# Hybrid flow backbone: a gather moved behind the subtraction in one stage, and the last stage on two buffers instead of eight

**Profile.** One profiled execution on the slowest core, in us unless ns is written; L12 is line 12 of the kernel. 1 busy time (PEld: TensorE's weight loads), 2 busy tenths in 40 slices (PEclk: granted clock), 3 DMA queues, 4 the chain that ended last, 5 costly groups with the idle time before them and its releaser, 6 DMA issues. The chain is left out here.

```text
span 2939.4 us, 31495 instructions
## 1 busy us (share of the span) xinstructions
PE 2379.5 (81%) x10537; PEld 1751.7 (60%) x10538; DVE 1557.7 (53%) x2113; ACT 996.3 (34%) x1313; POOL 621.6 (21%) x601
## 2 busy tenths in 40 slices
PE   5399968888895449999996778995997827999991
PEld 0278845556563038888884566763665726888780
DVE  2245554344332245665563878974772236576755
ACT  1122134233332034554452321123652105455641
POOL 0233314452211200000000434211413331000002
PEclk9999969999997569999998898997998968999995
DMA  9311054465442957767653763337853346687846
GB/s 384 112 40 47 22 172 154 143 206 159 136 104 71 327 214 282 257 242 290 234 208 137 246 232 108 111 93 180 215 132 101 108 166 215 229 314 290 325 178 250
DMA packets 314886, 546.08 MB, mean 186 GB/s; under 512 B 113593, under 2 KB 158229, under 8 KB 308630
## 3 DMA queue, kind: packets, MB, share of 16 engines
q1 hardware_dynamic: 201794, 396.47, 39.5%
q0 software_dynamic: 26096, 85.62, 8.4%
q10 hardware_dynamic: 86884, 62.57, 6.9%
HBM read 432.75 MB, written 126.51 MB: 190 GB/s over the span
## 5 line engine op out<-in xcount | busy, mean ns | idle before, releaser
L2765 DVE TENSOR_TENSOR ex_gu_lo<-mw_gu,ex_gu_hi 128x2048 fp32r<-128x2048 f32 x128 | 287.3, 2287 | 79.8 <-ACT ex_gu_hi L2685 79.6
L2685 ACT ACTIVATE ex_gu_hi<-mw_gu 128x2048 fp32r<-128x2048 f32 x128 | 237.5, 1910 | 165.7 <-DVE ex_y L2812 159.1
L2660 POOL TENSOR_TENSOR ex_at<-ex_slots,ex_nil 128x1 int32<-128x1 int32 x53 | 19.0, 359 | 803.2 <-PE ex_ps_x L2837 798.2
L1794 PE MATMUL at_ps_o<-at_pT,at_v_one 128*128 128x512 f32 x336 | 179.9, 617 | 9.3 <-ACT at_total L1569 9.3
L2843 PE MATMUL ex_ps_g<-ex_gu_hi,ex_xT_hi 128*128 128x512 f32 x408 | 170.3, 417 | 8.7 <-issue 5.3
L2843 PE MATMUL ex_ps_y<-ex_d_hi,ex_hT_hi 128*128 128x512 f32 x408 | 166.1, 407 | 9.1 <-DVE ex_d_lo L2765 7.7
L2765 DVE TENSOR_TENSOR ex_d_lo<-mw_d,ex_d_hi 128x2048 fp32r<-128x2048 f32 x64 | 143.8, 2288 | 55.4 <-ACT ex_d_hi L2685 55.4
L1557 ACT ACTIVATE at_pT<-at_ps_s 128x512 f32<-128x512 f32 x168 | 99.6, 594 | 212.5 <-PE at_ps_s L1787 212.3
L2843 PE MATMUL ex_ps_g<-ex_gu_lo,ex_xT_hi 128*128 128x512 f32 x408 | 165.4, 405 | 0.0
L2843 PE MATMUL ex_ps_g<-ex_gu_hi,ex_xT_lo 128*128 128x512 f32 x408 | 165.2, 405 | 0.0
L2843 PE MATMUL ex_ps_y<-ex_d_lo,ex_hT_hi 128*128 128x512 f32 x408 | 161.4, 396 | 0.0
(11 more groups left out here) (489 smaller groups left out, 5752.9 us busy)
## 6 DMA issues: line engine op xcount, KB each, us to landing
mw_gu<-in_moe_w_gate SPq DMA_DIRECT2D x32, 2048.0 KB, 10.8
mw_gu<-in_moe_w_up SPq DMA_DIRECT2D x32, 2048.0 KB, 15.7
mw_d<-in_moe_w_down SPq DMA_DIRECT2D x32, 2048.0 KB, 7.7
y_d<-ex_y ACTq DMA_DIRECT2D x51, 512.0 KB
mod_mod_w<-in_ada_w SPq DMA_DIRECT2D x24, 1024.0 KB, 10.9
ro_mod_w<-in_ada_w SPq DMA_DIRECT2D x24, 1024.0 KB, 32.3
y_d<-at_zero POOLq DMA_DIRECT2D x36, 512.0 KB, 5.3
edge_d<-rows_d ACTq DMA_DIRECT2D x64, 160.0 KB, 2.8
```

The lines of the kernel that those rows point to most:

```text
L1794: nc.tensor.matmul(ps_o[:, :], v_one[:, kt, g:g + 2, :].rearrange("p a d -> p (a d)"), pT[u % 3][:, :], start=(u == plan.first[i, g]), sto ...
L2660: nc.gpsimd.tensor_tensor(at[:, :], slots[:, bass.ds(within(n, most), 1)], nil[:, :], ALU.add).then_inc(S["at_ready"], 1)
L2685: nc.scalar.activation(dst, src, ACT.Copy).then_inc(sem, 1)
L2765: sub = lambda dst, a, b, sem: nc.vector.tensor_tensor(dst, a, as_f32(b), ALU.subtract).then_inc(sem, 1)
```

**Starting point.**

| what | value |
|---|---|
| time, median of 3 runs | 2943.93 us (2941.15 to 2944.36) |
| the profiled execution: time, span | 2941.15 us, 2939.4 us |
| TensorE busy, share of the span | 81% |
| VectorE, ScalarE, GpSimd busy | 53%, 34%, 21% |
| `project_tiles`, from its first gather to the next phase | 1597.1 to 1758.0 us |
| in it, seven turns (1651.92 to 1743.28 us): TensorE busy | 89.75 of 91.36 us, granted clock 0.96 |
| in it, VectorE line 420, 128x1024, shortest and median | 1.283 and 3.258 us |
| in it, last store of the low part issued | 1753.28 us |
| last phase, first issue to the end of the span | 2888.7 to 2939.4 us |
| in it, last product of VectorE starts | 2935.66 us |

**Task.**

```python
# end of a layer's experts: two rows of y per token, weighted and added, then the gated residual
    return jnp.zeros_like(h).at[tok_s].add(y[dest] * gate_s[:, None])
# reference():
        x_lat = x_lat + g2 * f_lat                       # layer 0 and layer 1
        # layer 1, entry and convolution branch
        h_lat = rms_norm(x_lat, norm1_g[l]) * (1.0 + sc1) + sh1
            p_lat, p_ctx = h_lat @ w_in, h_ctx @ w_in
            d_lat = conformer_conv(p_lat[..., 3 * C_W:], d_dw[i], d_dw_b[i], d_ln_g[i], d_ln_b[i])
```

**Modification.** In `project_tiles` GpSimd's `gather(i + 2)` now stands behind `rest_lo(i)` instead of ahead of it, and the three small loads of `o.cols` stand behind the loop instead of in its turns 2 to 4. In `combine`, the eight buffers for x and the sixteen for y become two and four, used in turn, so that the load of tile i waits for the store of tile i-2 and its gather for the sum of tile i-2. The weighting of the first row moves from ScalarE to VectorE, and each operation and each store covers 1024 columns instead of two halves of 512.

```diff
@@ project_tiles, SyncE @@
-                    if 2 <= i < 5:
-                        sp.dma_start(o.cols[:, i - 2, :], (dw_b, ln_g, ln_b)[i - 2].rearrange("(c p) -> p c", p=P),
-                                     allow_slow_non_contiguous=True).then_inc(S["cols_in"], 16)
                 for p in range(2):
                     sp.wait_ge(ns.stored[p], 16 * NT // 2)
+                for j, src in enumerate((dw_b, ln_g, ln_b)):
+                    sp.dma_start(o.cols[:, j, :], src.rearrange("(c p) -> p c", p=P), allow_slow_non_contiguous=True
+                                 ).then_inc(S["cols_in"], 16)
                 sp.wait_ge(S["cols_in"], 48)
@@ project_tiles, GpSimd @@
                 for i in range(NT):
-                    if i + 2 < NT:
-                        ns.gather(pool, i + 2)
                     if i and i + 1 < NT:
                         ns.root(pool, i + 1)
                     ns.rest_lo(pool, i)
                     if i == 0:
                         ns.root(pool, 1)
+                    if i + 2 < NT:
+                        ns.gather(pool, i + 2)
@@ combine @@
-        x = [ph.sb(f"x{i}", [P, D]) for i in range(nt)]
-        y = [[ph.sb(f"y{j}{i}", [P, D]) for i in range(nt)] for j in range(2)]
+        x = [ph.sb(f"x{p}", [P, D]) for p in range(2)]
+        y = [[ph.sb(f"y{j}{p}", [P, D]) for p in range(2)] for j in range(2)]
...
-                for i in range(nt):
-                    sp.dma_start(x[i][:, :], k.x_d[i * P:(i + 1) * P, :]).then_inc(x_in[i], 16)
-                for i in range(nt):
-                    for half in range(2):
-                        c = slice(half * 512, (half + 1) * 512)
-                        sp.wait_ge(done, 2 * i + half + 1)
-                        sp.dma_start(k.out[0, i * P:(i + 1) * P, c], x[i][:, c]).then_inc(out, 16)
-                sp.wait_ge(out, 16 * 2 * nt)
+                for i in range(nt + 1):
+                    if i < nt:
+                        if i >= 2:
+                            sp.wait_ge(out[i % 2], 16 * (i // 2))
+                        sp.dma_start(x[i % 2][:, :], k.x_d[i * P:(i + 1) * P, :]).then_inc(x_in[i % 2], 16)
+                    if i:
+                        j = i - 1
+                        sp.wait_ge(done, j + 1)
+                        sp.dma_start(k.out[0, j * P:(j + 1) * P, :], x[j % 2][:, :]).then_inc(out[j % 2], 16)
+                for p in range(2):
+                    sp.wait_ge(out[p], 16 * (nt // 2))
...
-                        pool.indirect_dma_start(y[j][i][:, :], None, k.y_d,
-                                                bass.IndirectOffsetOnAxis(k.dest[:, j, i:i + 1], 0)).then_inc(y_in[j][i], 16)
-
-            @block.scalar
-            def _(act):
-                for i in range(nt):
-                    act.wait_ge(y_in[0][i], 16)
-                    nc.scalar.activation(y[0][i][:, :], y[0][i][:, :], ACT.Copy, scale=k.weight[:, 0, i:i + 1]).then_inc(weighed, 1)
+                        if i >= 2:
+                            pool.wait_ge(done, i - 1)
+                        pool.indirect_dma_start(y[j][i % 2][:, :], None, k.y_d,
+                                                bass.IndirectOffsetOnAxis(k.dest[:, j, i:i + 1], 0)).then_inc(y_in[j][i % 2], 16)
...
-                    for half in range(2):
-                        n, c = 2 * i + half + 1, slice(half * 512, (half + 1) * 512)
-                        a, b = y[0][i][:, c], y[1][i][:, c]
-                        dve.wait_ge(weighed, i + 1)
-                        dve.wait_ge(y_in[1][i], 16)
-                        nc.vector.scalar_tensor_tensor(b, b, k.weight[:, 1, i:i + 1], a, ALU.mult, ALU.add).then_inc(mixed, 1)
-                        dve.wait_ge(mixed, n)
-                        nc.vector.tensor_tensor(b, b, gate[:, c], ALU.mult).then_inc(gated, 1)
-                        dve.wait_ge(gated, n)
-                        dve.wait_ge(x_in[i], 16)
-                        nc.vector.tensor_tensor(x[i][:, c], x[i][:, c], b, ALU.add).then_inc(done, 1)
+                    p = i % 2
+                    a, b = y[0][p][:, :], y[1][p][:, :]
+                    dve.wait_ge(y_in[0][p], 16 * (i // 2 + 1))
+                    step(nc.vector.tensor_scalar(a, a, k.weight[:, 0, i:i + 1], None, ALU.mult))
+                    dve.wait_ge(y_in[1][p], 16 * (i // 2 + 1))
+                    step(nc.vector.scalar_tensor_tensor(b, b, k.weight[:, 1, i:i + 1], a, ALU.mult, ALU.add))
+                    step(nc.vector.tensor_tensor(b, b, gate[:, :], ALU.mult))
+                    dve.wait_ge(x_in[p], 16 * (i // 2 + 1))
+                    nc.vector.tensor_tensor(x[p][:, :], x[p][:, :], b, ALU.add).then_inc(done, 1)
```

More of the change, by code:

```diff
@@ L2897, in combine @@
         gate = ph.sb("gate", [P, D])
-        x = [ph.sb(f"x{i}", [P, D]) for i in range(nt)]
-        y = [[ph.sb(f"y{j}{i}", [P, D]) for i in range(nt)] for j in range(2)]
[L2900 to L2903, removed]
+        x = [ph.sb(f"x{p}", [P, D]) for p in range(2)]
+        y = [[ph.sb(f"y{j}{p}", [P, D]) for p in range(2)] for j in range(2)]
+        gate_in, chain_v = ph.sem("gate_in"), ph.sem("chain_v")
+        x_in = [ph.sem(f"x_in{p}") for p in range(2)]
+        y_in = [[ph.sem(f"y_in{j}{p}") for p in range(2)] for j in range(2)]
+        out = [ph.sem(f"out{p}") for p in range(2)]
+        done = ph.sem("done")
         with nc.Block() as block:
@@ L2931, in _ @@
+                        pool.indirect_dma_start(y[j][i % 2][:, :], None, k.y_d,
+                                                bass.IndirectOffsetOnAxis(k.dest[:, j, i:i + 1], 0)).then_inc(y_in[j][i % 2], 16)
             @block.vector
             def _(dve):
+                step = chain(dve, chain_v)
                 dve.wait_ge(gate_in, 16)
                 for i in range(nt):
-                    for half in range(2):
-                        n, c = 2 * i + half + 1, slice(half * 512, (half + 1) * 512)
-                        a, b = y[0][i][:, c], y[1][i][:, c]
-                        dve.wait_ge(weighed, i + 1)
-                        dve.wait_ge(y_in[1][i], 16)
-                        nc.vector.scalar_tensor_tensor(b, b, k.weight[:, 1, i:i + 1], a, ALU.mult, ALU.add).then_inc(mixed, 1)
-                        dve.wait_ge(mixed, n)
-                        nc.vector.tensor_tensor(b, b, gate[:, c], ALU.mult).then_inc(gated, 1)
-                        dve.wait_ge(gated, n)
-                        dve.wait_ge(x_in[i], 16)
-                        nc.vector.tensor_tensor(x[i][:, c], x[i][:, c], b, ALU.add).then_inc(done, 1)
+                    p = i % 2
[7 more added lines that the diff above has]
+                    nc.vector.tensor_tensor(x[p][:, :], x[p][:, :], b, ALU.add).then_inc(done, 1)
```

**Predicted.** It took a closed loop of late gather, sum, modulation and subtraction, no longer TensorE, to set the turn: 2944 + 62 (gathers) + 1.5 (small loads) + 5 (last phase), about 3012 us, range 2985 to 3032; chance of slower 0.95.

**After the run.** Change in run time: +2.7%.

| | time, us | against before, ratio (95% interval) |
|---|---|---|
| kernel before | 2942.54 median (2938.49 to 2944.36) | |
| kernel after | 3022.56 median (3020.98 to 3025.16) | 1.0274 (1.0257 to 1.0292) |

A forecast was written before the change was run, and what follows sets the result against it.

The forecast's parts named there:

- The free gather: Steady turns before the change: the gather lands about 6.5 us after issue, near 1689, is used at 1691.11, and costs nothing.
- The closed circle: Gather behind the subtraction: sum some 10.5 us late, delaying next subtraction and gather; +8 us a turn, about +6 for tile 2.
- The short VectorE row: VectorE's row, no longer overlapping the subtraction, takes 1.28 instead of 3.28 us, giving back 2 us a turn.
- TensorE's clock: Slower alternative: TensorE loses its clock in the new gaps and sets a turn of over 22 us, near 3035 us.
- Late gathers landing early: Strongest way to no slowdown: late gathers land within about 2 us, turn stays near 13 us, end near 2945 us.
- The small loads: Small loads, now last, land up to 4.7 us after an issue that follows the last store: +1.5 us.
- The last phase: Two buffers make each pair of tiles wait for sum, gather and sum, about 10 us a pair: +5 us with last store.

**Why the forecast of a slowdown held, and where its sum was off.**

The main cause is that the gather of a tile, which before went out a whole turn earlier, is now issued only behind the subtraction of the tile two places before it, and so closes a circle that TensorE no longer hides: with that one move in the kernel before, it took 3008.74 us, 1.0221 (1.0204 to 1.0238) times as long, and its turns in `project_tiles` went from 13.05 to 21.36 us. With the gather put back and the rest of the change kept, the turns were 13.14 us and the time 2954.92 us. The circle runs through three engines: GpSimd's subtraction and gather, VectorE's sum and then its modulation of an earlier tile, ScalarE's high part, and the next subtraction.

- **The free gather.** The prediction said that before the change the gather cost nothing, because it landed about 2 us ahead of its use. It held: VectorE did not wait at line 417, its first operation on a gathered row, in the seven steady turns before; after, it waits 9.4 us a turn for the gather there (65.7 us in seven turns).
- **The closed circle.** It said that VectorE's fixed order puts the next modulation, and so the next subtraction and the next gather, behind the late sum, +8 us a turn. It held: the turns grew by 8.37 us, 58.6 us in seven. For the one turn before them it said 6 us; from the stage's first gather to the second subtraction 54.78 us became 61.91, +7.1.
- **That the distance matters.** In the kernel before, a gather also goes out 0.16 us behind a subtraction, but for the tile three ahead of the subtracted one. With a third buffer and the changed kernel's gather issued for the tile three ahead, GpSimd's order was that of the kernel before again, the turns were 13.06 us and the time 2958.25 us.
- **The short VectorE row.** It said that VectorE's product of line 420 would take 1.28 us instead of 3.28, once it no longer overlaps the subtraction. It does, in every turn.
- **TensorE's clock.** As the way to a still longer time it named a turn of over 22 us set by a TensorE at a lower clock, near 3035 us; by its own terms a turn of 22 us comes to some 3019 us, and 3035 belongs to one of about 24. The granted clock of the seven turns did fall from 0.96 to 0.80, and behind a gap of 6.52 us the matmuls start 0.43 us apart for about 2.7 us, then 0.24 us. But in these turns TensorE was idle for 46.7 of 149.92 us, and none of VectorE's waits ends with it. It lost time that it had over. In the turn behind them, where VectorE has no gather left to wait for, the lower clock did count: the matmuls behind the gap started 0.43 us apart from 1804.28 to 1809.12, VectorE stood idle for 3.32 us instead of 2.02 in front of the product that needs their result (line 916), and the last two subtractions were 8.57 us apart instead of 7.27, +1.3 us.
- **Late gathers landing early.** The named way to no slowdown was a landing within 2 us. The gather landed 6.3 us after its issue, and 5.2 us where the two stores of the subtraction's results were moved away from it, which shortened the turn by 1.2 us, the stage by 9.7 us and the time by 13 us. The Trainium skill, "DMA: Bandwidth & Descriptors", section "Issuing engines are not separate DMA queues", states that DMAs issued by different engines run on the same 16 DMA engines and interleave; the trace agrees, as stores issued by SyncE cost GpSimd's gather 1.1 us.
- **The small loads.** Forecast +1.5 us at the stage's end, measured 1.3 us (GpSimd's idle time there, 5.11 to 6.4 us; it stayed at 5.11 with the gather moved and the loads left in the loop).
- **The last phase: the step that missed.** It was put at +5 us, from a pair of tiles every 10 us by the round of sum, gather and sum, and took 10.7 us more (50.7 to 61.4 us). First, the round that the prediction counted is longer than 10 us: with the gather of `project_tiles` put back and this phase left as changed, its gathers landed 7.6 us after their issue (median), VectorE waited for nothing else, and from the sum of a tile to that of the tile two ahead it was 13.2 to 13.7 us in the first turns and 11.5 to 12.7 us in the last. With x alone back on eight buffers and loaded at once, the gathers landed in 6.0 us (median), a pair took 11.3 to 11.8 us and the phase 58.9 us. Second, there is a round that it did not count: the load of x waits until a store has landed. In the changed kernel the chain that ended last runs through it: the last store and load in that chain took 6.25 and 5.17 us, and with the sum's last operation of 1.2 us and the issues that is again near 13 us. SyncE's list puts each store behind the next load, which waits for the store before, so these stores follow one another end to end. With only x on two buffers, and the gathered rows on eight, the phase took 62.1 us, so either round nearly holds the phase alone. The wide operations and the weighting that VectorE took over from ScalarE add 2.7 us of VectorE's busy time (32.99 to 35.72 us), in a phase where it waits for transfers; how much of that shows in the time was not measured.

The sum: 58.6 + 7.1 + 1.3 us in the last turn + 1.3 us for the small loads make the 68.3 us of the stage, where 63.5 were forecast. With 10.7 us of the last phase that is 79 us of the measured 80. The two traces themselves differ by 84.5 us: some 5.6 us more lie before and between the stages, in code that the change leaves alone; the stretch between the stages varied by 7.6 us among all kernels run, so no cause in the change is claimed for it. The forecast of 3012 us was thus some 10 us short, about half of that in the last phase.

**What to carry to other kernels.**

Where every engine runs its list in order, ask of a transfer not where it stands but how long lies between its issue and its use, and what must happen in between: here an early issue hid 6.5 us of landing at no cost, and one step later the same transfer sat in a circle with three engines. Moving it back, or issuing it one tile further ahead on a third buffer, gave GpSimd the same order and the kernel the same time (2954.92 and 2958.25 us), so the third buffer was not what was missing. When buffers are reduced to two, write down every round that they close (use to gather to use, store to load to use): the slowest sets the pace, and undoing one leaves the other, as in the last phase here (61.4 us with both rounds, 58.9 and 62.1 us with one).

**What the runs showed of the hardware.**

VectorE's line 420 on 128x1024 takes 1.28 us alone and 3.28 us when it starts just behind GpSimd's subtraction: in one turn before the change the subtraction ran from 1690.91 to 1693.31 and line 420, started at 1691.11, ended at 1694.39, about 1.1 us after it. The Trainium skill, "SBUF — State Buffer", section "Who interferes with whom", states that a VectorE instruction with two SBUF inputs contends with a GpSimd instruction that reads SBUF; the trace agrees. Here the longer row did no visible harm: the turn with 3.28 us is the one of 13.05 us, in which TensorE is busy for 98% of the time.

GpSimd's first indirect DMA of a pair took 1.79 us to issue in a turn before the change, beside VectorE's operations of lines 420 and 423, and 0.99 us after it, where VectorE stood waiting. The second of the early pair took 0.97 us although VectorE was then at work on operations of the same width (lines 423 and 426), so what lengthens the first is not shown. Before the change the longer issue was hidden; after it, the issue of 0.99 us stands on the circle, ahead of the second half of the gather.
